# Third expert weight with four consecutive rows on each partition, and z transposed with a stride of four

### Which function is being tuned?

```python
for e in range(N_EXPERTS):                                   # 32
    z = jax.nn.silu(t @ p['w1'][e]) * (t @ p['w3'][e])       # (384,1024)@(1024,512)
    y = y + gates[:, e:e + 1] * (z @ p['w2'][e])             # (384,512)@(512,1024)
```

### What does the change do?

A second view of w2 puts rows 4p to 4p+3 on partition p, so that a partition's part of the chunk is 16 KB in one piece. All loads of w2 in the main loop use it. `transpose_z` reads z with a stride of four columns, so that partition p of block j holds column 4p+j of z, to match. The overflow path keeps the old view.

```diff
@@ -98,6 +98,7 @@
     w2_v = w2[0].rearrange("e (j p) n -> e p j n", p=P)
+    w2c_v = w2[0].rearrange("e (p j) n -> e p (j n)", p=P)
@@ -596,8 +597,6 @@
-                if src is w2_v:
-                    slot = slot.rearrange("p (j n) -> p j n", j=JF)
                 eng.dma_start(slot, src[e]).then_inc(moe_landed[slot_of(c)], 16)
@@ -617,19 +616,19 @@
-                    load(i, c2, w2_v, i * 2 + s - 1)
+                    load(i, c2, w2c_v, i * 2 + s - 1)
-            load(0, 5, w2_v, 0)
+            load(0, 5, w2c_v, 0)
-            load(PAIRS, 0, w2_v, NE - 1)
+            load(PAIRS, 0, w2c_v, NE - 1)
@@ -952,9 +951,9 @@
             def transpose_z(e):
                 eng.wait_ge(z_ready, e + 1)
+                rows = z.rearrange("t (p j) -> t j p", j=JF)
                 for j in range(JF):
-                    mm = eng.transpose(bank[6][:, j * CAP:(j + 1) * CAP], z[:, j * P:(j + 1) * P],
-                                       ident[0:CAP, 0:CAP])
+                    mm = eng.transpose(bank[6][:, j * CAP:(j + 1) * CAP], rows[:, j, :], ident[0:CAP, 0:CAP])
                 mm.then_inc(zT_done, 1)
```

### Where does the old version spend its time?

How to read it: one execution, slowest core, us unless ns; L and a number is a source line. 1 busy time by engine, 2 the same in 40 slices (tenths; PEclk the granted TensorE clock), 3 DMA queues, 4 the chain that set the end, 5 groups by cost and what they waited for, 6 DMA issues and landing times.

```text
span 1162.4 us, 14941 instructions
## 1 busy us (share of the span) xinstructions
PE 1054.2 (91%) x4961; PEld 881.2 (76%) x4961; DVE 855.1 (74%) x1030; ACT 714.6 (61%) x909; POOL 281.7 (24%) x188
## 2 busy tenths in 40 slices
PE   3797978979999999995999999999999999999980
PEld 2587978979999966454788888888888888888860
DVE  4789496292054268245799999999999999999975
ACT  5663626624343266211787888888888878788752
POOL 0235352545555500301111011111110111101001
PEclk9898988999999998895999999999999999999995
DMA  9994322242444289335599999999999999999704
GB/s 347 316 221 159 126 89 73 73 145 73 145 145 165 108 286 344 147 143 230 214 361 374 375 369 370 369 368 381 366 370 378 370 379 373 373 375 363 281 15 166
DMA packets 84114, 300.08 MB, mean 258 GB/s; under 512 B 6434, under 2 KB 20994, under 8 KB 75882
## 3 DMA queue, kind: packets, MB, share of 16 engines
q1 hardware_dynamic: 79050, 285.22, 67.0%
q0 software_dynamic: 3536, 9.54, 2.6%
q10 hardware_dynamic: 1488, 4.79, 1.2%
HBM read 285.08 MB, written 14.46 MB: 258 GB/s over the span
## 4 chain that ended last, share of the span: by engine, by line
PE 78%; DVE 11%; ACT 6%; issue 2%; DMA 2%; POOL 1%; SPq 0%; ACTq 0%; DVEq 0%; POOLq 0%
PE bank L929 10%; PE bank L930 10%; PE bank L931 10%; PE bank L806 6%; PE bank L807 6%; PE bank L808 6%; PE bank L948 5%; PE bank L949 5%; PE bank L950 5%; PE bank L853 4%; PE bank L917 2%; PE bank L772 2%; PE bank L773 2%; DVE lru L1574 2%; PE bank L793 1%
## 5 line engine op out<-in xcount | busy, mean ns | idle before, releaser
L543 DVE TENSOR_TENSOR subs<-ring,subs 128x1024 fp32r<-128x1024 f32 x189 | 228.4, 1222 | 18.6 <-ACT subs L1311 13.8
L485 POOL TENSOR_TENSOR subs<-ring,subs 128x1024 fp32r<-128x1024 f32 x72 | 180.6, 2514 | 223.8 <-ACT subs L1060 223.8
L1311 ACT ACTIVATE subs<-ring 128x1024 fp32r<-128x1024 f32 x192 | 203.9, 1063 | 45.3 <-PE bank L931 44.8
L806 PE MATMUL bank<-h_hl,subs 128*128 128x384 f32 x512 | 179.9, 351 | 30.9 <-POOL subs L485 14.8
L1060 ACT ACTIVATE subs<-ring 128x1024 fp32r<-128x1024 f32 x108 | 112.9, 1058 | 104.3 <-PE bank L808 91.7
L807 PE MATMUL bank<-h_hl,subs 128*128 128x384 f32 x512 | 176.8, 345 | 0.0
L808 PE MATMUL bank<-h_hl,subs 128*128 128x384 f32 x512 | 176.6, 345 | 0.0
L929 PE MATMUL bank<-subs,moe_hl 128*128 128x512 f32 x384 | 155.5, 405 | 4.5 <-DVE subs L543 2.7
L931 PE MATMUL bank<-subs,moe_hl 128*128 128x512 f32 x384 | 152.8, 398 | 0.0
L930 PE MATMUL bank<-subs,moe_hl 128*128 128x512 f32 x384 | 152.3, 397 | 0.0
L806 PEld LDWEIGHTS bank<-h_hl,subs 128*128 128x128 f32 x512 | 99.8, 195 | 35.7 <-issue 21.6
(11 more groups left out here) (244 smaller groups left out, 1973.1 us busy)
## 6 DMA issues: line engine op xcount, KB each, us to landing
ring<-in_w SPq DMA_DIRECT2D x64, 2048.0 KB, 10.0
gate_w<-in_w SPq DMA_DIRECT2D x16, 2048.0 KB, 10.1
slot<-in_w SPq DMA_DIRECT2D x16, 2048.0 KB, 9.9
ring<-in_w_in SPq DMA_DIRECT2D x14, 2048.0 KB, 8.5
ring<-in_w_ada SPq DMA_DIRECT2D x12, 2048.0 KB, 10.0
expert_rows<-ones SPq DMA_DIRECT2D x1, 5120.0 KB, 39.0
expert_rows<-lru SPq DMA_DIRECT2D x27, 160.0 KB
ring<-in_w_rnn_out SPq DMA_DIRECT2D x2, 2048.0 KB, 7.6
```

Source lines behind the costliest of these rows:

```text
L485: eng.tensor_tensor(pair[:, 1], src, pair[:, 0].bitcast(F32), ALU.subtract).then_inc(done, 1)
L543: eng.tensor_tensor(sub[:, 1, :], moe_slots[slot_of(c)][:, j * QUART:(j + 1) * QUART], sub[:, 0, :].bitcast(F32), ALU.subtract).then_inc(m ...
L806: eng.matmul(ps[:, 0:T], pair[:, 1, k, :], x[:, 0, k, :], start=(k == 0), stop=False)
L1311: eng.activation(moe_sub(j)[:, 0, :], moe_slots[slot_of(c)][:, j * QUART:(j + 1) * QUART], ACT.Copy).then_inc(moe_hi, 1)
```

### How fast was the old version?

| what | value |
|---|---|
| time, three runs | 1161.1, 1164.63 and 1165.13 us; median 1164.63 |
| span of the profiled execution, first to last instruction | 1162.4 us |
| busy share of the span | PE 91%, weight loads 76%, VectorE 74%, ScalarE 61%, GpSimd 24% |
| HBM | 285.08 MB read, 14.46 MB written, 258 GB/s over the span |
| DMA packets | 84114, of which 75882 under 8 KB |
| chain that ended last | PE 78%, DVE 11%, ACT 6%, DMA 2% |

### Faster or slower?

The kernel needs nearly the same time, 0.35% more.

The changed kernel took 1168.99 us (median of 12 runs, 1166.85 to 1175.29) and the kernel before, run beside it, 1165.17 us (median of 12, 1161.1 to 1168.92). The ratio is 1.0035, with a 95% interval of 1.0019 to 1.0052: slower by about 4 us. The profiled execution of the changed kernel took 1167.81 us, with a span of 1166.0 us.

The account below looks back on a forecast made before the run. The prediction took TensorE's own instructions to bound the expert loop. It added about 4 us for the strided z transposes and nothing for the DMA to 1164.6 us, giving 1168.5 us, with a range of 1163 to 1172.5 us.

Parts of the forecast that it names:

- TensorE's own instructions set the pace of the expert loop: In the steady expert loop, only gapless matmuls and transposes form the chain of waits, one expert every 17.96 us.
- a strided transpose costs what the strided transposes of the gathered rows already cost: On TensorE's path, each of four z transposes takes 36 ns more: 0.144 us per expert, 4.6 us over 32 experts.
- The one doubtful step: For the z transposes, 4.6 us was more a ceiling than a middle, as half the stride may cost less; about 4 us.
- a discount that does not exist: For the z transposes, about 4 us was taken instead of 4.6, since a stride of four may cost less than eight.
- a chunk that lands sooner has nobody waiting for it: In the expert loop, weight chunks land before TensorE needs them, so larger DMA pieces were counted as no gain.
- The way to the other side: Stride of four free and first gather, waited for 5.7 us, landing some 3 us sooner: about 1161.5 us.
- the small gathers: In the expert loop, larger packets could delay them, a smaller risk: issued at 869.9 us, needed only at 883.5 us.

### Why was the prediction right?

The main cause of the 4 us is the stride in the transposes of z; of the new layout no effect was measured. With the strided transposes alone, on the old layout of w2, the kernel took 1171.42 us against 1164.93 (ratio 1.0052, 1.0034 to 1.0069) and 18.113 us per expert; with the new layout alone it took 1165.38 us (1.0008, 0.9997 to 1.0019) and 17.963 us per expert, the pace of the kernel before.

That TensorE's own instructions set the pace of the expert loop was right. The chain of waits there is made of matmuls and transposes only, in both kernels, at 17.963 us per expert before and 18.113 us after. The step, 0.150 us, is the growth of the four z transposes from 0.28 to 0.43 us and nothing more, and it repeats in every expert.

That a strided transpose costs what the strided transposes of the gathered rows already cost, 36 ns more than a contiguous one, was right. It measured 0.150 / 4 = 37.5 ns, and taking the stride out of the gathered rows' transposes gave back 0.303 / 8 = 38 ns each, in a kernel that then took 1152.61 us (ratio 0.9898). Over 32 experts the sum is 4.8 us where 4.6 was worked out; the measured ratio of 1.0035 is 4.1 us, with an interval of 2.2 to 6.1 us. The weight load itself grew by more, from 141 to 210 ns, and about half of that showed on the path. Successive loads overlap: four strided ones of 210 ns took 0.67 us together and not 0.84.

The one doubtful step was to call 4.6 us a ceiling, since a stride half as wide as the known one might cost less, and to write 4. It is the full price: a version with a stride of only two columns also had weight loads of 208 ns and transposes of 0.43 us, and took 1169.73 us (1.0045, 1.0023 to 1.0067). So it was partly luck that the forecast of 1168.5 us came within half a microsecond of the measured 1168.99: the 4 us rested on a discount that does not exist, and 1164.6 and 4 make 1168.6. The Trainium skill, in SBUF — State Buffer, under "Door 1: The DMA port swizzle", says that accesses that share a 16-byte line keep full bandwidth, given at least two hits per line, and that one can stride over 4 fp32 for free. For TensorE's weight loads of fp32 the trace does not bear this out: a stride of two elements, which has two hits per line, costs 208 ns where contiguous reads cost 141, and a stride of four costs 210.

That a chunk that lands sooner has nobody waiting for it was right. The chunks landed in about 8 us instead of 10 and no wait of TensorE became shorter for it: two single waits went from 2.7 to 2.4 and from 1.9 to 1.8 us, but they did so with the strided transposes alone too, and not with the new layout alone. The way to the other side that the prediction named, a first gather that lands some 3 us sooner, did not occur: TensorE waited 5.7 us for it before and after. Nor did the small gathers suffer noticeably; their median landing went from 7.1 to 7.5 us, about 14 us being there for it.

### What carries over to other kernels?

When a layout is changed so that a DMA gets longer pieces, look at who reads the tile behind it: here the rows had to be matched by a strided transpose, and 0.15 us per expert on the engine that sets the pace came on top of loads for which nobody waited. A layout is worth its packets only where the trace shows a wait for the load. The price of a new access pattern can often be read from an instruction of the same shape that already has it; here the row transposes gave the change's price to within 2 ns. They also showed that the old stride costs twice as much, 0.30 us per expert. Whether it pays to remove it is not shown: the version without it, at 1152.61 us, multiplied rows of w1 and w3 with columns that do not belong to them, and to match them in the same way the loads of w1 and w3 would need pieces of 2 KB instead of 16 KB, which no run tried.

### What did the runs show of the hardware?

A stride in a weight load of 80x128 fp32 had one price for two, four and eight columns: 204 to 210 ns instead of 139 to 141. On TensorE's chain that was 37 to 38 ns per transpose for strides of four and eight; with a stride of two the pace was 18.127 us, which is 41 ns per transpose if all of it is put down to them.

The landing time of the weight chunks was not a measure of the packets. It was 10.0 us before, and near 8 us both with the larger packets alone and with the stride alone, which keeps packets of 4 KB. DMA issues of the kernel before, 700 to 1100 us, for comparison:

```profile
ring<-in_w SPq DMA_DIRECT2D x44, 2048.0 KB, 10.0
...
xcy<-h_rows,idx POOLq DMA_INDIRECT x21, 7.1
```

Within that one execution the landing moved by as much, at the same packets and the same pace of 17.96 us. Its shortest, median and longest landing, first for the chunks issued between 700 and 800 us, then for those between 1000 and 1085 us:

```profile
DMA to landing us min/median/max: 10.1/10.4/11.0
```

```profile
DMA to landing us min/median/max: 7.4/8.0/9.0
```

What sets the landing time is open. The faster kernel with all strides gone does not settle it: at 17.66 us per expert its landing was 10.0 us, no longer than before. Nor did the DMA engines set the pace there: with all strides gone, the stretch from 700 to 1000 us had a DMA share of 1.00 and 379 GB/s, and neither TensorE nor ScalarE waited for a chunk. The stretch in the kernel before and then in that kernel (columns: stretch; its length; busy us and count of PE, PEld, DVE, ACT, POOL; granted clock; DMA share; GB/s):

```profile
700.00:1000.00 300.00, 300.00 (x1407) 245.21 (x1406) 279.62 (x284) 241.84 (x285) 47.84 (x51) 1.00 0.98 372
```

```profile
700.00:1000.00 300.00, 300.00 (x1429) 243.43 (x1428) 282.69 (x290) 246.04 (x290) 22.88 (x51) 1.00 1.00 379
```

The start of the expert stage varies between executions by as much as the change costs: the first transposes began between 541.7 and 546.1 us in six profiles, one of each kernel, before any instruction that the change touches. The second expert's step took 15.4 us in three of them, 16.9 to 17.0 us in two others, and 16.7 us in the one without strides. The stretches show the granted clock with it. It is at 0.50, the level of 1.2 GHz, while TensorE mostly waits for the first gather; in the second expert it averages 1.00 in the kernel before and 0.89 with the layout alone. The two kernels, in that order:

```profile
530.00:545.00 15.00, 6.27 (x33) 6.00 (x32) 6.76 (x42) 0.48 (x3) 2.69 (x6) 0.50 0.61 253
...
563.00:578.00 15.00, 12.35 (x58) 9.90 (x58) 13.57 (x15) 12.69 (x15) 1.98 (x3) 1.00 0.74 270
```

```profile
530.00:542.00 12.00, 4.72 (x26) 4.63 (x27) 4.14 (x27) 0.48 (x3) 2.68 (x6) 0.50 0.50 194
...
559.00:575.00 16.00, 13.35 (x55) 10.61 (x55) 13.46 (x14) 12.48 (x15) 1.97 (x3) 0.89 0.70 248
```

So a difference of a third of a per cent is read better from the pace of the steady loop, exact to 0.01 us per expert here, than from one span.
